# Attention chain started earlier, state spill later, and the last down column by pieces in a hybrid decoder block

### What does this kernel compute?

```python
u = rmsnorm(h) ; proj = u @ W_in          # T=2048 tokens, D=2048, d_in=12816
aq,ak,av,gq,gk,gv,g_lr,g_r,gate_a,gate_b = split(proj)
A = sliding-window GQA (window 128, 32 query heads of 64, 4 kv heads, sink logits)
G = gated linear attention (4 heads, dk 256, dv 512, low-rank forget gate)
G = rmsnorm_per_head(G) * silu(g_r)
h = h + (sigmoid(gate_a) * A + sigmoid(gate_b) * G) @ W_out
h = h + (silu(v2 @ w_g) * (v2 @ w_u)) @ w_d      # v2 = rmsnorm(h), hidden 5632
out = rmsnorm(h)
```

### Which lines change?

The attention chain is put into the queue after the first gate group of unit (0, 0) instead of after the unit. For GLA head 0 the drain of the chain and what follows it (gate work of the next head, state init) come after the value groups of tiles 0 and 1; for the other heads they stay. The spill of head 3's state in the first half is issued after the last store of the output projection. The next half's norm sleeps 10 ticks instead of 7 between load and first use. In the last down column the first four tiles go through the weights piece by piece, as all tiles of the other columns do, and the last four tile by tile; the load of h for a tile is issued one tile later.

```diff
--- before.py
+++ after.py
@@ -599,7 +599,7 @@
             grp_feat(slot, kp * 128, 128, tb, evk)
             tick()
 
-    def proj_unit(u, slots):
+    def proj_unit(u, slots, half):
         kvh, tb = u
         st_ = (kvh * 2 + tb) % 2
         aq, asg = a_q[st_], a_sg[st_]
@@ -618,6 +618,8 @@
             grp_feat(slots[1], pr * 128, 128, tb, evg)
             if pr == 3 and tb == 1:
                 issue_load()
+            if u == (0, 0) and pr == 0:
+                chain_q.append(att_blocks(half))
             tick()
 
     def vap(kvh, gblk):
@@ -884,7 +886,7 @@
         c3(a)
         yield
         c3(b_)
-        if t0 == NTL - 2 and half == 0:
+        if t0 == NTL - 2 and half == 0 and h < 3:
             spdma(sd[h], st_.flat, st_.all, [("sd", h)], ("ss", h % 2))
         yield
 
@@ -907,14 +909,17 @@
                 tick()
             if tb == 0:
                 gates_fin(h, 1)
-        drain(chain_q)
-        gbank[0] = "s"
-        if h == 0 and half == 0:
-            copy("pool", vprev.ap, vT.ap[:, NTL - 1, :].rearrange("p (a b) -> p a b", a=4), vT.k(NTL - 1, NTL),
-                 vprev.all)
-        if h + 1 < 4:
-            side_q.append(gates_side(h + 1))
-        s_init(half, h)
+        def settle():
+            drain(chain_q)
+            gbank[0] = "s"
+            if h == 0 and half == 0:
+                copy("pool", vprev.ap, vT.ap[:, NTL - 1, :].rearrange("p (a b) -> p a b", a=4), vT.k(NTL - 1, NTL),
+                     vprev.all)
+            if h + 1 < 4:
+                side_q.append(gates_side(h + 1))
+            s_init(half, h)
+        if h > 0:
+            settle()
         sv, sr, sb2 = take(), take(), take()
         for p in range(4):
             if p > 0:
@@ -926,6 +931,8 @@
                 if t == NTL - 1:
                     issue_load()
                 tick()
+                if h == 0 and t == 1:
+                    settle()
             for t in (2 * p, 2 * p + 1):
                 def evr(b, t=t):
                     tmp = g_tmp[t % 2]
@@ -1014,6 +1021,8 @@
             if g == 3:
                 par.append(norm2_tile(t))
         hstore(len(seq) - 1)
+        if half == 0:
+            spdma(sd[3], Sst[1].flat, Sst[1].all, [("sd", 3)], ("ss", 1))
 
     def ffn_gu(half):
         n = [0]
@@ -1128,7 +1137,7 @@
     def norm1_one(t):
         buf = xnr[t % 2]
         norm1_load(1, t, buf)
-        for _ in sleep(7):
+        for _ in sleep(10):
             yield
         ss, ssk = scol()
         S.op("act", lambda e: e.activation(out=X.ap[:, :, t * 128:(t + 1) * 128],
@@ -1193,20 +1202,21 @@
             memset("pool", tail_ring[0].ap, 0.0, wres(fr) + sum([q.all for q in tail_ring], []))
             tail_loads(0)
             tail_loads(1)
-        for t in range(NTL):
-            b = bank("m")
+        for tg, step_ in ((0, 4), (4, 1), (5, 1), (6, 1), (7, 1)):
+            bs = [bank("m") for _ in range(step_)]
             for p in range(np3):
-                part(p, t, b, sl[p])
-                if t == NTL - 1:
-                    issue_load()
-                if p < 2:
+                for t in range(tg, tg + step_):
+                    part(p, t, bs[t - tg], sl[p])
+                    if t == NTL - 1:
+                        issue_load()
+                    if p == np3 - 1:
+                        i = 3 * NTL + t
+                        down_evac(half, t, 3, bs[t - tg], i % 4)
+                        if half == 1:
+                            par.append(tail_final(t, i % 4))
+                        if t > 0:
+                            hload(i + 2)
                     tick()
-            i = 3 * NTL + t
-            down_evac(half, t, 3, b, i % 4)
-            if half == 1:
-                par.append(tail_final(t, i % 4))
-            tick()
-            hload(i + 3)
         drain(side_q)
         drain_par()
         pools["m"], pools["s"] = [0, 1, 2], [3, 4, 5, 6, 7]
@@ -1251,9 +1261,7 @@
         for kvh in range(4):
             slots = (take(), take())
             for tb in range(2):
-                proj_unit((kvh, tb), slots)
-                if (kvh, tb) == (0, 0):
-                    chain_q.append(att_blocks(half))
+                proj_unit((kvh, tb), slots, half)
             if kvh == 1:
                 gbank[0] = "m"
                 side_q.append(spaced(gates_side(0)))
```

### Where does the old version spend its time?

How to read it: one execution, slowest core, us unless ns; L and a number is a source line. 1 busy time by engine, 2 the same in 40 slices (tenths; PEclk the granted TensorE clock), 3 DMA queues, 4 the chain that set the end, 5 groups by cost and what they waited for, 6 DMA issues and landing times.

```text
span 3825.8 us, 50315 instructions; the slowest of 8 cores (3805.6 to 3825.8 us)
## 1 busy us (share of the span) xinstructions
PE 3710.5 (97%) x18688; PEld 1722.7 (45%) x18688; DVE 1199.8 (31%) x1919; ACT 964.5 (25%) x2028; POOL 753.0 (20%) x756
## 2 busy tenths in 40 slices
PE   5999899999999999999999999999999999999998
PEld 3444444444444444444444444444444444444443
DVE  4477534422301111011116774434223111110003
ACT  2455433423200000011115554334241000000000
POOL 2233333432100000000002323334311010100000
PEclk8999999999999999999999999999999999999999
DMA  9545265449976666478683442664398778763565
GB/s 132 80 53 77 27 94 75 54 77 175 153 89 78 77 75 80 68 123 146 115 118 52 64 63 34 94 94 60 61 211 141 122 115 130 108 84 64 116 120 157
DMA packets 426417, 368.85 MB, mean 96 GB/s; under 512 B 13728, under 2 KB 378272, under 8 KB 426048
## 3 DMA queue, kind: packets, MB, share of 16 engines
q0 software_dynamic: 373856, 268.58, 52.9%
q1 hardware_dynamic: 52320, 97.06, 9.4%
HBM read 586.78 MB, written 47.38 MB: 166 GB/s over the span
## 4 chain that ended last, share of the span: by engine, by line
PE 92%; DMA 5%; DVE 2%; issue 1%; ACT 0%; POOL 0%; DVEq 0%; SPq 0%; POOLq 0%; ACTq 0%
PE ps L368 81%; PE psS L368 8%; DMA wsl<-w_d 1%; DMA xn<-x 1%; DMA hd<-hw 1%; DMA xnr<-x 1%; PE ps L703 1%; PE psS L506 1%; DMA hw<-x 0%; PE psS L868 0%; DVE a_sd L686 0%; DVE a_sel L665 0%; DMA hd<-hsl 0%; DVE a_sm L668 0%; ACT a_P L373 0%
## 5 line engine op out<-in xcount | busy, mean ns | idle before, releaser
L368 PE MATMUL ps<-X,wsl 128*128 128x512 bf16 x8832 | 1941.4, 380 | 2.6 <-DVE X L376 2.6
L368 PEld LDWEIGHTS ps<-X,wsl 128*128 128x128 bf16 x8832 | 853.9, 98 | 1044.3 <-issue 43.1
L368 PE MATMUL ps<-wsl,X 128*128 128x512 bf16 (+1 forms) x3328 | 730.0, 375 | 2.0 <-DMA wsl<-w_in 2.0
L368 PEld LDWEIGHTS ps<-wsl,X 128*128 128x128 bf16 x3328 | 325.2, 99 | 357.0 <-issue 9.4
L376 DVE TENSOR_TENSOR ffT<-ps,silu 128x512 bf16<-128x512 f32 x176 | 121.7, 692 | 1051.2 <-PE ps L368 1051.2
L368 PE MATMUL ps<-wsl,ffT 128*128 128x512 bf16 x1716 | 382.8, 382 | 6.0 <-DMA wsl<-w_d 5.0
L373 ACT ACTIVATE silu<-ps 128x512 bf16<-128x512 f32 x176 | 105.1, 597 | 1101.8 <-PE ps L368 1101.8
L368 PEld LDWEIGHTS ps<-wsl,ffT 128*128 128x128 bf16 x1716 | 168.0, 98 | 207.7 <-issue 12.6
L368 PE MATMUL psS<-wsl,ffT 128*128 128x512 bf16 x1100 | 246.1, 381 | 3.8 <-DMA wsl<-w_d 3.8
L349 POOL DMA_DIRECT2D wsl<-w_g x44 | 51.2, 1164 | 955.0 <-PE ps L368 954.4
L368 PE MATMUL ps<-wsl,mT 128*128 128x512 bf16 x1024 | 225.9, 380 | 0.0
(11 more groups left out here) (164 smaller groups left out, 2512.3 us busy)
## 6 DMA issues: line engine op xcount, KB each, us to landing
wsl<-w_in POOLq DMA_DIRECT2D x40, 2048.0 KB, 20.1
wsl<-w_g POOLq DMA_DIRECT2D x44, 1024.0 KB, 12.6
wsl<-w_u POOLq DMA_DIRECT2D x44, 1024.0 KB, 18.2
wsl<-w_d POOLq DMA_DIRECT2D x16, 1920.0 KB, 16.3
hsl<-hd SPq DMA_DIRECT2D x96, 256.0 KB, 7.2
wsl<-w_in POOLq DMA_DIRECT2D x20, 1024.0 KB, 14.8
hw<-x SPq DMA_DIRECT2D x64, 256.0 KB, 10.0
wsl<-w_out POOLq DMA_DIRECT2D x8, 2048.0 KB, 26.3
```

The lines of the kernel that those rows point to most:

```text
L368: ins = e.matmul(o_, lhsT=l_, rhs=r_, start=s0, stop=s1)
```

### How long did it take before?

| | |
|---|---|
| median of 3 runs | 3824.05 us (3817.86 to 3828.62) |
| profiled execution | 3827.35 us; span 3825.8 us on its slowest core (1), 3805.6 us on its shortest (2) |
| TensorE busy | 3710.5 us, 97% |
| VectorE / ScalarE / GpSimd busy | 1199.8 / 964.5 / 753.0 us |
| granted TensorE clock of core 1 | 0.988 |

### What happened to the run time?

Run time went down by 0.96%.

The changed kernel took 3785.16 us (median of 4 runs, 3782.08 to 3791.37), the kernel before 3820.95 us (median of 4). The ratio of the runs is 0.9904, 95% interval 0.9886 to 0.9922: 36 us faster.

What follows compares the result with a forecast made beforehand. TensorE, busy 97% of the span, bounds the kernel; only idle gaps and slow matmuls behind them can go. Core 1 loses 23 + 12 + 17 = 52 us, to about 3774; core 2 35, to 3771; forecast 3776 us, range 3764 to 3794.

Steps and rivals of the forecast that it cites:

- the attention chain: After the last query/key group, TensorE's waits and slow matmuls go: about 11.5 us in each half, 23 us.
- the late weights: Last down column: waits of 5.0 and 3.8 us for the third weight piece go, about 12 us with slow matmuls.
- the norm's sleep: Next norm: a wait of 6.9 us goes on core 1, none on core 2, few on other cores.
- those two gaps: Attention chain and last down column, the only terms for core 2: 35 us off 3805.6, to 3771.
- way to the other side: Later h loads in last down column, earlier chain delay VectorE: 10 us per half and column, about 3835 us; slower 0.02.
- the state spill: State spill: 6.9 us goes on core 1, about 17 us together with the next norm and the clock; none on core 2.

### Why was the prediction right, and where its sum was off?

The forecast was 3776 us, 3764 to 3794, faster; measured were 3785.16 us and a ratio of 0.9904 (0.9886 to 0.9922). The mechanism was right for the parts that made the gain: the attention chain, the late weights and the norm's sleep. That the sum came out so near is in part luck. For a core with only those two gaps it said 35 us, and the mean over the cores is 33.1 us, but the chain gave 2.5 us less and the down columns 2.7 us less than forecast, while the norm's sleep, which the forecast took for a matter of core 1, gave 4.9 us on the mean of all cores.

**The main cause: the attention chain ends under other work.** Before, 4 of its 68 steps were left when the query/key groups of GLA head 0 were done, and TensorE, with nothing else in its order, waited 3.03, 1.54, 2.78 and 1.54 us for VectorE and GpSimd in each half and ran its next group in 5.35 instead of 3.63 us. Started four ticks earlier, the chain ends among the groups, and TensorE is busy without a break there, at a granted clock of 1.00 instead of 0.70. That stage fell from 49.0 to 33.3 us in each half on all cores (before 48.6 to 49.0 us in the second). With the chain and its settling put back, the mean span rose from 3779.2 to 3796.0 us, by 16.8 us; by stages their part is 20.5 us. With the early chain alone, its drain and gate work left where they were, the mean span was 3770.1 us, so the four ticks by themselves are worth 25.9 us against the run without them.

**The chain's size.** The forecast was 23 us net, 13.3 us of drain per half less 3.5 us of work plus 1.7 us of the slow group, and 20.5 us came. Gross it gave more than forecast: 17.5 us per half in the query/key stage and the groups behind it, less 3.5 us of attention matmuls that only moved into units 0 and 1, so about 28 us. The term that was missed is a cost: the change also settles head 0 two ticks later, and the scans of the next head's gate work then stand on VectorE ahead of g_attm (the masked scores of GLA head 0), which TensorE waits for: 1.4 to 1.9 us, four times, 6.7 us on every core. With the settling alone put back in front of the value groups, the query/key stage kept its 33.3 us, the waits for g_attm were gone and 7.3 us came back (mean span 3770.1 instead of 3779.2 us). The deferral was not needed, since all 68 steps had been issued by then. The forecast's way to the other side did name waits for VectorE, but put them down to the earlier chain and the loads of h; it was the deferral that made them.

**The last down column.** The forecast was 12 us for the weights' late third piece. The two columns fell by 6.8 and 2.5 us on the mean of the cores, and by 5.3 and 7.3 us on core 2, on which the forecast had checked it; the size holds for that core and is too large for the mean, since the wait for the piece differed from core to core before, from 3.7 to 7.2 us in the first half and from 0.6 to 6.3 us in the second. With four tiles per piece no core waits for w_d, the down weights. The later loads of h, named as a danger, cost TensorE nothing that the trace shows: the last column of the first half took 76.9 us on every core.

**The norm's sleep.** The forecast was 6.9 us and a clock loss, about 8.5 us, on core 1, nothing on core 2, and a wait that few other cores have. The kernel before has it on all eight cores, from 0.3 us on core 2 to 6.9 us on core 1, six of them 2.1 us or more. The second down column fell from 87.6 to 78.2 us on core 1, from 79.1 to 78.0 us on core 2 and by 4.9 us on the mean. The column and the sleep together, put back, raised the mean span by 14.9 us and brought back waits of 5.2, 6.3 and 10.0 us on core 1.

**The step that failed: the state spill.** The forecast took core 1's wait of 6.9 us for hb (the buffer in which h waits for the next norm) in the output projection as caused by the spill of head 3's state, without a reason, and counted it as gone, about 8.5 us with the clock. It was not: the last column of that stage took 33.1 to 42.1 us over the cores after, as before, and core 5, which had 33.1 us before, had 42.1 us and became the slowest. With the spill alone put back the mean span was 3776.9 us, no longer than with the change (3779.2 us), and in one run a core had the same wait in the second half, which has no spill. The chain of waits of the changed kernel on core 5 shows what holds the stage up (start, us, what):

```profile
885.14 12.29 DMA hd<-hw
...
897.91 12.50 DMA hd<-hw
...
911.31 15.26 DMA hd<-hw
...
938.53 15.03 DMA hd<-hw
...
954.05 10.36 DMA hd<-hw
964.49 9.07 DMA hw<-x
```

Stores of h take 10 to 15 us each and must land before a load of x can reuse their buffer, and the next store stands behind that load in the same queue: the store of 885.14 lands at 897.4, the load goes out at 897.50, the next store at 897.91. The last load, of 964.49, then comes late to VectorE. Why this takes longest on one core in one run and on another in the next was not tried and stays open.

So 3785 instead of 3776 us is worked out, as an estimate from the stages, as: 7.3 us of new waits, which had no term in the sum, and one core that still pays up to 9.0 us (42.1 against 33.1) in the output projection, against a chain term that was larger than forecast before those waits are taken off (20.5 + 7.3 = 27.8 against 23 us).

### What carries over to other kernels?

When a queue of dependent small steps is drained at a stage's end, count its steps against the ticks that are left: four steps too many cost 13 us twice here, and starting the queue four ticks earlier cost nothing but the 3.5 us of its matmuls, which moved. Price every move of side work by what stands behind it in each engine's order, not only by what it leaves: work put off by two ticks landed in front of the one small operation that TensorE waited for. A wait that shows on some cores and not on others needs more than its place in the program before a cause is named; undo that one part first. And look at that wait on every core before calling it one core's: the norm's wait was on all eight.

### What did the runs show of the hardware?

**Two scans took 2.34 us or 3.56 us**, the same instructions on the same shapes. In the slow case GpSimd was at work beside them: a product of 2.01 us, then two scalings that took 4.02 us together, while in the run with the settling put back the same two took 3.12 us without a scan beside them. The Trainium skill, page "SBUF — State Buffer", section "Who interferes with whom", says that a VectorE instruction with two SBUF inputs contends with a GpSimd instruction that reads SBUF; these rows agree with it, and no run isolated it.

**A pair of cores at a clock of 0.81 with TensorE fully busy.** In the traces of all four experiments two neighbouring cores (0 and 1, or 4 and 5, once both pairs) were granted 0.81 for 142 to 161 us in the attention units of one half. The windows view of the run with the settling put back, 150:220, cores 3 and 5:

```profile
core 3: us, PE busy (x) PEld busy (x) DVE busy (x) ACT busy (x) POOL busy (x), PEclk, DMA share, GB/s
150.00:220.00 70.00, 70.00 (x421) 31.88 (x419) 50.52 (x82) 37.08 (x96) 22.87 (x19) 1.00 0.44 63
```

```profile
150.00:220.00 70.00, 70.00 (x356) 29.60 (x355) 43.06 (x66) 31.49 (x79) 19.39 (x16) 0.82 0.46 61
```

TensorE was busy for all 70 us on both, and did 421 matmuls on one and 356 on the other; unit 1 took 41.4 instead of 34.4 us. Unlike the half clock behind a gap, no idle time stands before it. The Trainium skill, page "TensorE: Matmul & The Clock Gate", section "Seeing it yourself", describes a third clock state of 13/16 of the full clock and says that it takes a whole die. The value agrees (0.81). The reach does not in these traces, as two cores of a die of four held it and the other two stood at 1.00; an untraced execution with the column and the sleep put back did have all four cores of a die at a mean clock of 0.81 to 0.82, so both occur.
